# First norm's factors per token picked off a diagonal by VectorE, and V scaled in six portions

## What was changed

The step in which TensorE turned the factors is replaced by one on VectorE. There `rstd` is multiplied by the identity, repeated for each of the eight tiles, and summed along the free axis, which leaves each partition its own token's factor. The buffer `mix`, not yet in use, holds the product. V's eight tiles are scaled in six steps of 1, 1, 2, 1, 1 and 2 tiles, one behind each half of the second, third and fourth K tile. The product with V waits for all six.

```diff
-    steps = [("ss",), ("K", 0, 0), ("rT",), ("K", 0, 1), ("p", "q", 0)]
+    steps = [("ss",), ("K", 0, 0), ("pick",), ("K", 0, 1), ("p", "q", 0)]
     for j in range(1, NJ):
         if j == NJ - 1:
             steps.append(("p", "q", j))
-        steps += [("K", j, 0), ("K", j, 1)]
+        steps += [("K", j, 0), ("vs", 2 * j - 2), ("K", j, 1), ("vs", 2 * j - 1)]
...
-                elif s[0] == "rT":
-                    act.wait_ge(rT_full, 1)
-                    act.activation(rstd_col[:, :], turn[0][:, 0:NT * 32].rearrange("p (s r) -> p s r", r=32)[:, :, 0],
-                                   ACT.Copy).then_inc(rstd_col_ready, 1)
...
-                elif s[0] == "rT":
-                    dve.wait_ge(rstd_col_ready, 1)
-                    dve.wait_ge(v_by_act, NT // 2)
-                    dve.wait_ge(v_by_dve, NT // 2)
-                    for t in range(NT):
+                elif s[0] == "pick":
+                    diagonal = mix.rearrange("p k t -> p (k t)")[:, 0:S].rearrange("p (t q) -> p t q", q=P)
+                    picked = link(dve.tensor_tensor(diagonal, rstd[:, :].rearrange("p (t q) -> p t q", q=P),
+                                                    ident[:, :].unsqueeze(1).broadcast_to([P, NT, P]), ALU.mult))
+                    dve.wait_ge(dve_chain, picked)
+                    turned = link(dve.tensor_reduce(rstd_col[:, :], diagonal, mybir.AxisListType.X, ALU.add))
+                elif s[0] == "vs":
+                    if s[1] == 0:
+                        dve.wait_ge(dve_chain, turned)
+                        dve.wait_ge(v_by_act, NT // 2)
+                        dve.wait_ge(v_by_dve, NT // 2)
+                    for t in range(s[1] * NT // (2 * NJ - 2), (s[1] + 1) * NT // (2 * NJ - 2)):
                         ins = dve.tensor_scalar(V[:, t, :], V[:, t, :], rstd_col[:, t:t + 1], None, ALU.mult)
                     ins.then_inc(v_scaled, 1)
...
-                elif s[0] == "rT":
-                    pe.wait_ge(rstd_ready, 1)
-                    v_bank_free(pe, 5)
-                    for t in range(NT):
-                        ins = pe.transpose(turn[0][:, t * 32:(t + 1) * 32], rstd[0:32, t * P:(t + 1) * P], ident[0:32, 0:32])
-                    ins.then_inc(rT_full, 1)
...
-                        pe.wait_ge(rstd_col_ready, 1)
...
-                        pe.wait_ge(v_scaled, 1)
+                        pe.wait_ge(v_scaled, 2 * NJ - 2)
```

More of the change, by code:

```diff
@@ L307, in build_program @@
         ss_full, rstd_ready = sem("ss_full"), sem("rstd_ready")
-        rT_full, rstd_col_ready = sem("rT_full"), sem("rstd_col_ready")
         h_own_ready = sem("h_own_ready")
```

## The computation

```python
def rmsnorm(x, g):
    xf = x.astype(jnp.float32)
    y = xf * lax.rsqrt(jnp.mean(xf * xf, axis=-1, keepdims=True) + EPS)
    return (y * g.astype(jnp.float32)).astype(x.dtype)

h = rmsnorm(x, norm1_g[layer])
...
proj = h @ w_in
q, k, v, gate_b, gate_c, u = jnp.split(proj, ...)
...
attn = dilated_attention(heads(q) * (HEAD_DIM ** -0.5), heads(k), heads(v))
```

## The kernel as it stood

| what | value |
|---|---|
| median of 3 runs | 285.62 us (285.59 to 285.82) |
| the profiled execution: its own time | 286.07 us |
| its span on the slowest core | 284.3 us |
| TensorE busy | 276.4 us, 97% |
| VectorE busy | 187.9 us, 66% |
| ScalarE busy | 119.2 us, 42% |
| share of TensorE in the chain that ended last | 95% |
| granted TensorE clock, by core | 0.995 to 1.0 |

### One profiled run, no edit

How to read it: one execution, slowest core, us unless ns; L and a number is a source line. 1 busy time by engine, 2 the same in 40 slices (tenths; PEclk the granted TensorE clock), 3 DMA queues, 4 the chain that set the end, 5 groups by cost and what they waited for, 6 DMA issues and landing times.

```text
span 284.3 us, 4915 instructions; the slowest of 8 cores (282.6 to 284.3 us)
## 1 busy us (share of the span) xinstructions
PE 276.4 (97%) x1910; PEld 249.5 (88%) x1910; DVE 187.9 (66%) x431; ACT 119.2 (42%) x226; POOL 1.7 (1%) x12
## 2 busy tenths in 40 slices
PE   8899999999999999999999999999999999999992
PEld 7688888878888889899989999999999999999981
DVE  2795471477556649697871239997777787777772
ACT  2973451433334332555574354334232332323252
POOL 2000000000000000000000000000000000000000
PEclk9999999999999999999999999999999999999999
DMA  7999974005561928999259599979999999624001
GB/s 195 246 291 254 308 238 115 0 1 121 178 160 61 206 91 222 297 314 339 89 139 236 179 272 304 316 238 327 345 320 344 330 291 330 256 76 143 6 0 74
DMA packets 17046, 58.64 MB, mean 206 GB/s; under 512 B 1904, under 2 KB 2288, under 8 KB 17024
## 3 DMA queue, kind: packets, MB, share of 16 engines
q1 hardware_dynamic: 16736, 57.88, 67.7%
q10 hardware_dynamic: 288, 0.46, 0.4%
HBM read 57.81 MB, written 0.52 MB: 205 GB/s over the span
## 4 chain that ended last, share of the span: by engine, by line
PE 95%; DMA 2%; ACT 1%; issue 0%; DVE 0%; SPq 0%; ACTq 0%
PE bank L942 30%; PE score L942 13%; PE bank L880 9%; PE bank L882 9%; PE bank L881 9%; PE bank L905 4%; PE bank L909 3%; PE bank L906 3%; PE bank L1025 3%; PE bank L1041 3%; DMA x_raw<-in_xt 2%; PE score L1008 1%; PE score L1009 1%; PE score L905 1%; PE score L909 1%; PE score L906 1%
## 5 line engine op out<-in xcount | busy, mean ns | idle before, releaser
L942 PEld LDWEIGHTS bank<-h_own,a_ring 128*128 128x128 f32 x256 | 30.8, 190 | 1.2
L942 PE MATMUL bank<-h_own,a_ring 128*128 128x132 f32 x256 | 30.9, 276 | 0.0
L942 PEld LDWEIGHTS bank<-h_norm,b_early 128*128 128x128 f32 x256 | 30.1, 190 | 0.6
L942 PE MATMUL bank<-h_norm,b_early 128*128 128x130 f32 x256 | 30.6, 274 | 0.0
L519 ACT ACTIVATE act_z<-z_g 128x128 f32<-128x128 f32 x22 | 6.8, 309 | 49.4 <-DVE z_g L694 49.4
L647 DVE TENSOR_TENSOR wd_lo<-wd_raw,wd_hi 128x1024 fp32r<-128x1024 f32 x21 | 25.6, 1218 | 0.0
L880 PE MATMUL bank<-h_hi,wk_hi 128*128 128x512 f32 x64 | 25.3, 395 | 0.0
L881 PE MATMUL bank<-h_lo,wk_hi 128*128 128x512 f32 x64 | 24.9, 390 | 0.0
L882 PE MATMUL bank<-h_hi,wk_lo 128*128 128x512 f32 x64 | 24.9, 389 | 0.0
L486 ACT ACTIVATE wd_hi<-wd_raw 128x1024 fp32r<-128x1024 f32 x22 | 23.0, 1044 | 0.0
L942 PE MATMUL score<-h_norm,b_early 128*128 128x130 f32 x192 | 22.9, 274 | 0.0
(11 more groups left out here) (182 smaller groups left out, 513.1 us busy)
## 6 DMA issues: line engine op xcount, KB each, us to landing
b_early<-in_wb SPq DMA_DIRECT2D x40, 512.0 KB, 11.6
wd_raw<-in_wd SPq DMA_DIRECT2D x22, 512.0 KB, 12.0
a_ring<-in_wa SPq DMA_DIRECT2D x16, 512.0 KB, 9.8
b_late<-in_wb SPq DMA_DIRECT2D x12, 512.0 KB, 13.3
x_raw<-in_xt SPq DMA_DIRECT2D x7, 512.0 KB, 6.1
wk_raw<-in_wk SPq DMA_DIRECT2D x4, 512.0 KB, 7.3
wv_raw<-in_wv SPq DMA_DIRECT2D x7, 256.0 KB, 5.9
x_own<-in_xo SPq DMA_DIRECT2D x1, 528.0 KB, 9.1
```

The source lines that it names most:

```text
L942: ins = pe.matmul(p, tile[:, k, :], rhs(k), start=first and k == ks[0], stop=last and k == ks[-1])
```

## Timing with the edit

Change in run time: -0.30%.

The kernel takes 285.06 us (median of 10 runs, 284.69 to 285.27); the kernel before, run beside it, 285.74 us (10 runs, 285.44 to 286.19). The ratio is 0.9970, with a 95% interval of 0.9959 to 0.9980: faster by 0.6 to 1.2 us. The two medians alone give 0.9976, a gain of 0.68 us, inside that interval. The slowest core of the profile after is core 4 (of before: core 6), so absolute times are not compared, only lengths between events of one core.

A forecast was written before the change was run, and what follows sets the result against it. TensorE was taken to bound the kernel, busy 97% of the span. 285.62 us less 0.80 us for the turns gave 284.82 us, plus 0.03 us allowed for waits: 284.85 us, 284.5 to 285.5 us in 8 of 10 cases.

The forecast's parts named there:

- their cost, 0.80 us: On TensorE, between the halves of the first K tile: removing the eight turns saves 0.80 us, all on the path.
- The two added passes: On VectorE, where scaling V stood: a multiply and a sum over 128x1024, estimated at 1.2 us each.
- mostly hidden: Scaling V in portions, 0.41 us a tile, mostly hidden because VectorE waits for TensorE between the K halves.
- keep its slack behind them, or nearly so: Second score product: 1.55 us of slack kept or nearly so, logits some 0.8 us later, TensorE 0.8 us sooner.
- the delay of 2 us: Softmax stretch: portions push VectorE behind, about 2 us reaches TensorE, ending at about 286.8 us; slower had chance 0.08.
- later K tiles keep their slack: After the first K tile: second K half drained about 0.8 us sooner, the following tiles keep their slack.
- small new waits: Allowance in the sum for small new waits, at no named place: 0.03 us added to 284.82 us.

## Review

### Why the prediction was right

The forecast was 284.85 us against a measured 285.06 us, and a gain of 0.77 us against 0.68 us between the medians, with an interval of 0.6 to 1.2 us.

- **Main cause: TensorE's eight small turns left a path on which TensorE never waits.** The prediction read their cost, 0.80 us, from the distance of two matmuls on either side of the turns (1.26 us, where two steps of 0.23 us make 0.46 us). Measured, the stretch from the first K product to the first score product went from 53.34 to 52.52 us on each of eight cores, 0.82 us, and from there to TensorE's last matmul everything kept its length within 0.03 us. With the eight turns put back, their results unread and the rest of the change in place, the stretch was 53.33 to 53.36 us and the time 285.86 us, against 285.78 us of the kernel before in the same comparison (ratio 1.0003, interval 0.9993 to 1.0012).
- **VectorE's part of the change gains nothing by itself.** With V scaled in portions but the turns left on TensorE, the second K half was drained without delay, and the time stayed (285.77 against 285.78 us, ratio 1.0000, interval 0.9991 to 1.0010).
- **The two added passes were priced rightly.** They were estimated at 1.2 us each from a pass of the same size, and took 1.22 us each. The Trainium skill, page "VectorE: DVE Perf Modes", section "The TRN2 errata — SBUF-src ops pay a fixed extra latency per instruction", gives an fp32 tensor_tensor add as (N+151)/0.96 ns, an estimate of 1.22 us for N = 1024. The trace agrees for the multiply, with 1.22 us. For the sum, which that formula does not cover, the trace shows 1.22 us too.
- **The portions do protect part of the gain.** The prediction only said that they are mostly hidden. With all of V scaled in a row behind the picking, VectorE fell behind until the weights of the third K tile came late: TensorE started that tile 0.14 us after its weights were done and 0.31 us later than with the portions. The stretch was 52.80 to 52.89 us, so that some 0.3 of the 0.82 us were lost there. The whole time (285.24 against 285.78 us before) has an interval that overlaps that of the change and does not settle it.
- **One step was wrong, without harm.** The second score product waits for the first logits, which VectorE makes from the first score product. The prediction let it keep its slack behind them, or nearly so, since the last portion (two tiles of V) delays VectorE by 0.8 us while TensorE comes 0.8 us sooner. But these two do not cancel. VectorE's drain of the last K half follows TensorE and also comes 0.8 us sooner; the portion uses that up, and the logits are done 56.3 us after the first K product, as before. The second score product comes 0.8 us sooner, so its slack fell from 1.55 to 0.76 us. The slack covered it: TensorE's step from the first to the second score product stayed at 4.54 us, and the delay of 2 us that the prediction held possible in the softmax stretch did not come. The forecast that later K tiles keep their slack was too kind in the same way: VectorE's wait ahead of draining the second half of the third K tile fell from 0.88 to 0.29 us.
- **The last 0.2 us** between forecast and result are not a step of the reasoning. 0.12 us lie in the starting value: the forecast went from 285.62 us, the median of three runs of the kernel before, and ten runs gave 285.74 us. The rest, 0.09 us, has no cause that the runs show, but it is small beside the scatter: in one profiled execution of the kernel before the first K product starts anywhere from 51.1 to 52.6 us into the span, depending on the core, and the slowest core sets the time. The sum's allowance of 0.03 us for small new waits was not needed, as no new wait of TensorE shows.

### What to carry to other kernels

Where the busiest engine shows no wait, price a step by the distance of its neighbours on that engine, not by the instructions' own time: the eight turns had a length of 0.68 us in the trace and were worth 0.82 us. In this kernel, work moved off that engine to one with gaps paid in full, because it was put where the other engine waits; in one row in front of the drains, it would have cost 0.3 us of the 0.82 us. Check each gap by what is left of it, since work that follows the busy engine comes sooner too and does not widen the slack. Events that are compared within one core, such as the first K product and the first score product, agree to 0.03 us and settle what whole times, which here range over 0.6 us or more from run to run, can only suggest.

### What was not expected of the hardware

- An interruption of a stream of large matmuls by small ones has a fixed part. Eight turns cost 0.82 us and 32 more cost 1.97 us where the clock stayed, 0.062 us each; by that slope eight are 0.49 us (estimate), and the other 0.33 us do not grow with their number. Some 0.2 us of these show in the steps at either end, from the last K product to the first turn (0.32 us) and between the first two K products behind (0.34 us), which are 0.23 us each in the stream.
- A run of forty turns, 2.6 us long, behind a steady stream of K products at a granted clock of 1.00, came with a fall to the lower level (1.2 GHz; matmuls in steps of 0.43 us in place of 0.23 us) on four of eight cores for some 3.4 us (61.78 to 65.18 us on one of them), although TensorE counts as busy throughout. On one core it began within the last turns, on another after four K products at the short step. It cost those cores 1.6 us more. With eight turns, in the kernel before, the granted clock stayed at 1.00 in this stretch on all cores. Why the other four cores kept the clock, and whether the number of turns or their kind matters, no run tells.
